# The small decay gates of a five-branch decoder step, made at another place in each layer

**Trace summary.** The page is one execution under the profiler, slowest core; times in us unless marked ns, Lnnn a source line. Parts: engine busy times, 40 slices in busy tenths (PEclk is TensorE's granted clock), DMA queues, the critical chain, the costliest instruction groups (busy, mean ns, idle before and its releaser), DMA issues. The chain is left out here.

```text
span 3000.2 us, 50007 instructions
## 1 busy us (share of the span) xinstructions
PE 2812.5 (94%) x21590; PEld 2672.3 (89%) x21590; DVE 1712.1 (57%) x2622; ACT 975.7 (33%) x1303; POOL 178.2 (6%) x209
## 2 busy tenths in 40 slices
PE   8999989989999999999999899999899999999997
PEld 7988979988889898899999888899798999989997
DVE  1464576666665747344434546765767647564444
ACT  1433342223342332223224233322323424222333
POOL 0000000000000003100000100000000000040000
PEclk9999999999999999999999999999999999999999
DMA  6776544465656557665556754444566564586652
GB/s 202 197 191 183 149 133 109 113 165 158 180 145 177 147 157 214 182 177 172 155 152 191 212 169 129 119 113 135 150 179 169 151 188 134 151 243 176 172 152 85
DMA packets 831004, 485.77 MB, mean 162 GB/s; under 512 B 25988, under 2 KB 812676, under 8 KB 829794
## 3 DMA queue, kind: packets, MB, share of 16 engines
q1 hardware_dynamic: 808880, 407.72, 50.3%
q0 software_dynamic: 20448, 68.92, 7.3%
q10 hardware_dynamic: 1456, 5.93, 0.6%
HBM read 466.28 MB, written 16.47 MB: 161 GB/s over the span
## 5 line engine op out<-in xcount | busy, mean ns | idle before, releaser
L638 PE MATMUL mb<-xsplit,wsplit 128*128 128x264 f32 (+1 forms) x5312 | 1576.8, 297 | 34.0 <-DVE wsplit L1504 26.8
L639 PE MATMUL mb<-xsplit,wsplit 128*128 128x264 f32 (+1 forms) x5312 | 1525.7, 287 | 0.0
L640 PE MATMUL mb<-xsplit,wsplit 128*128 128x264 f32 (+1 forms) x5312 | 1523.6, 287 | 0.0
L638 PEld LDWEIGHTS mb<-xsplit,wsplit 128*128 128x128 f32 (+1 forms) x5312 | 1017.7, 192 | 64.8 <-issue 41.6
L639 PEld LDWEIGHTS mb<-xsplit,wsplit 128*128 128x128 f32 (+1 forms) x5312 | 1018.0, 192 | 4.7
L640 PEld LDWEIGHTS mb<-xsplit,wsplit 128*128 128x128 f32 (+1 forms) x5312 | 1012.3, 191 | 1.1
L1504 DVE TENSOR_TENSOR wsplit<-ring,wsplit 128x1024 fp32r<-128x1024 f32 (+2 forms) x664 | 776.7, 1209 | 202.7 <-ACT wsplit L1234 190.1
L1234 ACT ACTIVATE wsplit<-ring 128x1024 fp32r<-128x1024 f32 (+2 forms) x664 | 662.9, 1043 | 140.3 <-PE mb L640 114.3
L1261 ACT ACTIVATE gbuf<-mb 128x264 f32<-128x264 f32 x160 | 62.6, 391 | 852.2 <-PE mb L640 827.2
L654 PE MATMUL mb<-work,bring 128*128 128x264 f32 x1280 | 310.6, 385 | 0.0
L1534 DVE TENSOR_TENSOR gbuf<-gbuf,mb 128x264 f32<-128x264 f32 x128 | 54.8, 428 | 403.8 <-PE mb L654 401.7
(11 more groups left out here) (474 smaller groups left out, 2095.8 us busy)
## 6 DMA issues: line engine op xcount, KB each, us to landing
ring<-in_w_in_dram SPq DMA_DIRECT2D x592, 512.0 KB, 4.8
bring<-in_w_branch_dram SPq DMA_DIRECT2D x160, 256.0 KB, 3.6
ring<-in_w_out_dram SPq DMA_DIRECT2D x64, 512.0 KB, 4.6
ring<-in_w_mem_kv_dram SPq DMA_DIRECT2D x32, 512.0 KB, 3.6
work<-in_cache_mem_k_dram POOLq DMA_DIRECT2D x16, 512.0 KB, 5.7
work<-in_cache_mem_v_dram POOLq DMA_DIRECT2D x16, 512.0 KB, 5.0
work<-in_state_gdn_dram POOLq DMA_DIRECT2D x8, 512.0 KB, 5.3
out_s_gdn_dram<-work POOLq DMA_DIRECT2D x8, 512.0 KB, 4.4
```

What stands on the lines that cost most here:

```text
L638: pe.matmul(bank[0:n, 0:T], wh, ah, start=first, stop=False)
L639: pe.matmul(bank[0:n, 0:T], wh, al, start=False, stop=False)
L640: mm = pe.matmul(bank[0:n, 0:T], wl, ah, start=False, stop=last)
```

**Starting point.**

| what | value |
|---|---|
| time, median of 3 runs | 3005.4 us (2998.86 to 3008.38) |
| span of the profiled execution | 3000.2 us |
| TensorE (PE) busy | 2812.5 us, 94% of the span |
| VectorE (DVE) busy | 1712.1 us, 57% |
| ScalarE (ACT) busy | 975.7 us, 33% |
| PE waiting for a wsplit half from DVE (L638), whole span | 26.8 us in 26 waits |
| PE waiting for the gates' masks from DVE (L845), whole span | 7.4 us in 2 waits |
| mean granted TensorE clock | 0.971 |

**Computes.**

```python
(..., gdn_a, gdn_b, ..., mem_q, mem_z, gate_pre) = split_in(x @ p['w_in'])
...
beta = jax.nn.sigmoid(gdn_b.astype(jnp.float32))
g = -jnp.exp(p['gdn_a_log'].astype(jnp.float32)) * jax.nn.softplus(gdn_a.astype(jnp.float32) + p['gdn_dt_bias'])
o_a, new_gdn = gated_delta_chunked(q_a, k_a, heads(gv), g, beta, s_gdn)
...
log_a = -LRU_C * r * jax.nn.softplus(-lam.astype(jnp.float32))
...
logits = jnp.einsum('bthd,bmhd->bhtm', q, mk).astype(jnp.float32) * HEAD_DIM ** -0.5
prob = jax.nn.softmax(logits, axis=-1).astype(mv.dtype)
return jnp.einsum('bhtm,bmhd->bthd', prob, mv)
```

**Patch.** In every layer the three groups of the gates' operations, on VectorE, ScalarE and TensorE, move ahead. VectorE's first three operations stand behind the second `stream(2)`, ahead of the computation of the page numbers; the others stand behind it and ahead of the copies of the memory keys' rows. ScalarE's operations stand two chunks before the attention. TensorE's four transposes and one product stand between `attend(0)` and `sample_attend(0)`, and VectorE's two copies of their results ahead of its part of `sample_attend(0)`. The products go to banks 2 and 3 of `bb` instead of 0 and 1, and the three scratch rows of the gates are rows 1 to 3 of `tmpA` instead of 0 to 2.

```diff
--- before.py
+++ after.py
@@ -394,7 +394,7 @@
         hit, cnt, thr = sm(7), sm(7), sm(7)
         prefix, numU = sm(1).bitcast(U32), sm(1).bitcast(U32)
         n88 = sm(IH, NB)
-        zT, spn, msk = (tmpA[0:NB, i_, :] for i_ in range(3))
+        zT, spn, msk = (tmpA[0:NB, i_ + 1, :] for i_ in range(3))
         sln = spl = sm(CPS)
         spe, sle = spn, sln
         gate_mask, egs = msk[:, 0:128], msk[:, 128:144]
@@ -834,18 +834,18 @@
                     stream(2)
                     pe.wait_ge(sem.stored, ready(l, MQ))
                     attend(0, H(MQ), mkT, mvr)
-                    pe.wait_ge(sem.stored, ready(l, MZ))
-                    sample_attend(0, MQ)
-
-
-                    stream(1)
                     pe.wait_ge(sem.small_e, base.small_e + 1)
                     for kind, src in enumerate((zT, abT)):
                         for t in range(2):
-                            pe.transpose(bb[:, 0, (2 * kind + t) * 8:(2 * kind + t + 1) * 8],
+                            pe.transpose(bb[:, 2, (2 * kind + t) * 8:(2 * kind + t + 1) * 8],
                                          src[:, t * P:(t + 1) * P], id8)
-                    mm = pe.matmul(bb[:, 1, 0:2 * IH * NB], ones[0:NB, :], gate_mask, start=True, stop=True)
+                    mm = pe.matmul(bb[:, 3, 0:2 * IH * NB], ones[0:NB, :], gate_mask, start=True, stop=True)
                     mm.then_inc(sem.gt_mm, 1)
+                    pe.wait_ge(sem.stored, ready(l, MZ))
+                    sample_attend(0, MQ)
+
+
+                    stream(1)
                     pe.wait_ge(sem.gt_ok, base.gt_ok + 1)
 
 
@@ -1311,6 +1311,16 @@
                     params(l)
                     stream(2 * CPS)
                     stream(2)
+                    ahead()
+                    act.wait_ge(sem.small_a, base.small_a + 1)
+                    act.activation(spe, spn, ACT.Exp, scale=-1.0)
+                    act.activation(sle, sln, ACT.Exp, scale=-1.0)
+                    ch(act.activation(negA, cols[:, 1:2], ACT.Exp))
+                    act.activation(spe, spe, ACT.Ln, bias=1.0)
+                    act.activation(sle, sle, ACT.Ln, bias=1.0)
+                    act.activation(abT, abT, ACT.Sigmoid).then_inc(sem.small_b, 1)
+                    act.wait_ge(sem.small_c, base.small_c + 1)
+                    act.activation(egs[:, 0:8], zT[:, NP:T], ACT.Exp).then_inc(sem.small_d, 1)
                     stream(2)
 
                     def attend(n):
@@ -1339,17 +1349,6 @@
                     attend(0)
                     sample_attend(0, KS)
 
-                    ahead()
-                    act.wait_ge(sem.small_a, base.small_a + 1)
-                    act.activation(spe, spn, ACT.Exp, scale=-1.0)
-                    act.activation(sle, sln, ACT.Exp, scale=-1.0)
-                    ch(act.activation(negA, cols[:, 1:2], ACT.Exp))
-                    act.activation(spe, spe, ACT.Ln, bias=1.0)
-                    act.activation(sle, sle, ACT.Ln, bias=1.0)
-                    act.activation(abT, abT, ACT.Sigmoid).then_inc(sem.small_b, 1)
-                    ahead()
-                    act.wait_ge(sem.small_c, base.small_c + 1)
-                    act.activation(egs[:, 0:8], zT[:, NP:T], ACT.Exp).then_inc(sem.small_d, 1)
                     stream(1)
                     stream(1)
                     stream(1)
@@ -1652,6 +1651,13 @@
                     dve.wait_ge(sem.param_cols, base.param_cols + 1)
                     stream(2)
 
+                    ahead()
+                    dve.wait_ge(sem.stored, last_stored(l, lambda c: c[0] == "narrow"))
+                    lam = qT[:, :, 0]
+                    v(dve.tensor_scalar(zT, abT, cols[:, 0:1], None, ALU.add))
+                    v(dve.scalar_tensor_tensor(spn, zT, -1.0, zT, ALU.mult, ALU.max))
+                    dve.scalar_tensor_tensor(sln, lam, -1.0, lam, ALU.mult, ALU.max).then_inc(sem.small_a, 1)
+
                     of_all = work[:, 0:P].rearrange("p (b g) -> p b g", b=NB)
                     mine = work[:, P:P + NPG]
                     v(dve.tensor_tensor(of_all, ptB[:, :].rearrange("p (b g) -> p b g", b=NB), bc(tb("page_of"), NPG), ALU.mult))
@@ -1662,6 +1668,22 @@
                     v(dve.tensor_scalar(goff[:, 8:9], tb("piece"), float(l * n_pool * 8), None, ALU.add))
                     v(dve.tensor_scalar(goff[:, 0:8], goff[:, 0:8], 8.0, goff[:, 8:9], ALU.mult, ALU.add))
                     dve.tensor_copy(pagesU[:, :], goff[:, 0:8]).then_inc(sem.pages_ok, 1)
+                    dve.wait_ge(sem.small_b, base.small_b + 1)
+                    v(dve.scalar_tensor_tensor(zT, zT, 0.0, spn, ALU.max, ALU.add))
+                    v(dve.tensor_scalar(negA, negA, -1.0, None, ALU.mult))
+                    v(dve.tensor_scalar(zT, zT, negA, None, ALU.mult))
+                    v(dve.tensor_scalar(sp4, lam, -1.0, 0.0, ALU.mult, ALU.max))
+                    v(dve.tensor_tensor(sp4, sp4, sln, ALU.add))
+                    v(dve.tensor_scalar(sn4, sp4, -LRU_C, None, ALU.mult))
+                    dve.tensor_scalar(sp4, sp4, LRU_C, None, ALU.mult).then_inc(sem.small_c, 1)
+                    dve.wait_ge(sem.small_d, base.small_d + 1)
+                    v(dve.tensor_copy(egs[:, 8:16], abT[:, NP:T]))
+                    for k in range(2):
+                        mm = dve.tensor_tensor(gate_mask[:, 64 * k:64 * k + 64].rearrange("p (r b) -> p r b", r=IH),
+                                               bh(egs[:, 8 * k:8 * k + 8], IH), bc(id8, NB), ALU.mult)
+                        if k == 0:
+                            v(mm)
+                    mm.then_inc(sem.small_e, 1)
                     for t in range(2):
                         dve.wait_ge(sem.rows_mm, base.rows_mm + t + 1)
                         ahead()
@@ -1752,32 +1774,11 @@
 
                     attend(0)
                     dve.wait_ge(sem.stored, ready(l, MZ))
+                    dve.wait_ge(sem.gt_mm, base.gt_mm + 1)
+                    v(dve.tensor_copy(gbt.rearrange("p k t r -> p (k t r)"), bb[:, 2, 0:32]))
+                    dve.tensor_copy(egb.rearrange("p k h b -> p (k h b)"), bb[:, 3, 0:128]).then_inc(sem.gt_ok, 1)
                     sample_attend(0)
 
-                    dve.wait_ge(sem.stored, last_stored(l, lambda c: c[0] == "narrow"))
-                    lam = qT[:, :, 0]
-                    v(dve.tensor_scalar(zT, abT, cols[:, 0:1], None, ALU.add))
-                    v(dve.scalar_tensor_tensor(spn, zT, -1.0, zT, ALU.mult, ALU.max))
-                    dve.scalar_tensor_tensor(sln, lam, -1.0, lam, ALU.mult, ALU.max).then_inc(sem.small_a, 1)
-                    dve.wait_ge(sem.small_b, base.small_b + 1)
-                    v(dve.scalar_tensor_tensor(zT, zT, 0.0, spn, ALU.max, ALU.add))
-                    v(dve.tensor_scalar(negA, negA, -1.0, None, ALU.mult))
-                    v(dve.tensor_scalar(zT, zT, negA, None, ALU.mult))
-                    v(dve.tensor_scalar(sp4, lam, -1.0, 0.0, ALU.mult, ALU.max))
-                    v(dve.tensor_tensor(sp4, sp4, sln, ALU.add))
-                    v(dve.tensor_scalar(sn4, sp4, -LRU_C, None, ALU.mult))
-                    dve.tensor_scalar(sp4, sp4, LRU_C, None, ALU.mult).then_inc(sem.small_c, 1)
-                    dve.wait_ge(sem.small_d, base.small_d + 1)
-                    v(dve.tensor_copy(egs[:, 8:16], abT[:, NP:T]))
-                    for k in range(2):
-                        mm = dve.tensor_tensor(gate_mask[:, 64 * k:64 * k + 64].rearrange("p (r b) -> p r b", r=IH),
-                                               bh(egs[:, 8 * k:8 * k + 8], IH), bc(id8, NB), ALU.mult)
-                        if k == 0:
-                            v(mm)
-                    mm.then_inc(sem.small_e, 1)
-                    dve.wait_ge(sem.gt_mm, base.gt_mm + 1)
-                    v(dve.tensor_copy(gbt.rearrange("p k t r -> p (k t r)"), bb[:, 0, 0:32]))
-                    dve.tensor_copy(egb.rearrange("p k h b -> p (k h b)"), bb[:, 1, 0:128]).then_inc(sem.gt_ok, 1)
                     stream(1)
                     dve.wait_ge(sem.gt_ok, base.gt_ok + 1)
```

More of the change, by code:

```diff
@@ L836, in _ @@
                     attend(0, H(MQ), mkT, mvr)
+                    pe.wait_ge(sem.small_e, base.small_e + 1)
+                    for kind, src in enumerate((zT, abT)):
+                        for t in range(2):
+                            pe.transpose(bb[:, 2, (2 * kind + t) * 8:(2 * kind + t + 1) * 8],
+                                         src[:, t * P:(t + 1) * P], id8)
+                    mm = pe.matmul(bb[:, 3, 0:2 * IH * NB], ones[0:NB, :], gate_mask, start=True, stop=True)
+                    mm.then_inc(sem.gt_mm, 1)
                     pe.wait_ge(sem.stored, ready(l, MZ))
@@ L841, in _ @@
                     stream(1)
-                    pe.wait_ge(sem.small_e, base.small_e + 1)
-                    for kind, src in enumerate((zT, abT)):
-                        for t in range(2):
```

(4 more changed lines are left out.)

**Forecast.** TensorE, busy 94% of the span, was taken to set the time. Per layer 6.5 + 2.2 - 5.55 = 3.2 us more, about 6 us over two layers, gave 3011 us, range 3002 to 3019.

**After the run.** Run time stayed within half a per cent, up by 0.19%.

The kernel after takes 3007.19 us (median of 19 runs, 3001.06 to 3013.67), the kernel before 3001.45 us (19 runs beside them, 2989.70 to 3009.04). The ratio is 1.0019 with a 95% interval of 1.0011 to 1.0028: 5.7 us slower, within 0.3%. The profiled execution has a span of 3005.0 us and a mean granted TensorE clock of 0.967, against 3000.2 us and 0.971.

A forecast was written before the change was run, and what follows sets the result against it.

The forecast's parts named there:

- The sum: Per layer: 6.5 us logits' wait plus 2.2 us behind the attention less 5.55 us gained, 3.2 us more.
- that last gain: Whole kernel, if the logits' wait were hidden: two layers save 6.7 us and the clock loss, about 2995 us; faster 0.09.
- The gain at the old place: Behind the samples' part: the index rotation follows the streamed products directly, saving TensorE 5.55 us a layer.
- The round trip at the new place: Behind the attention: 1.83 us for transposes, product and copies, some 0.4 us for two query operations; 2.2 us a layer.
- The wait at the logits: At the attention's logits: they share banks with the delayed memory keys' row copies and wait about 6.5 us a layer.
- The step that failed: Between the row copies: the second waits for the first one's store and ends at about 140.0 instead of 131.92.
- the slower outcome that the prediction named: Later key store takes 3 us more, clock loss exceeds the one removed by 2 us: about 3021 us; slower 0.34.
- The clock: At gates and logits: about 2.3 us lost at the rotation goes, the clock falls at the logits instead; roughly cancels.

**Why the prediction was right, and which of its terms were not.**

The prediction was 3011 us, 0.2% or 6 us above before, and no change by the 0.3% bound. Measured: 3007.19 us against 3001.45 us beside it, 5.7 us (3.3 to 8.4) slower. The side and the total came out, and so did the mechanism at both places. The sum did not: with the sizes measured in layer 0 its terms, 3.46 + 1.82 - 5.70, give -0.4 us a layer and not the 3.2 us forecast. That the total was met is in part luck.

**The main cause.** Making the gates early keeps VectorE from copying the memory keys' rows, and the first logits of the attention, which use the same PSUM banks, wait for these copies: 3.46 and 3.61 us, once a layer. That uses up what was gained at the gates' old place. Three runs show it. With the chain still early but its tail behind the row copies the kernel took 2996.02 us, 0.9977 of before (0.9966 to 0.9988), without any wait at the logits. With the changed order kept and only a second staging area, so that the second copy waits for no store, it took 2996.99 us, 0.9983 (0.9972 to 0.9993), with waits of 0.5 us. With the copies delayed about as long in the old kernel, by idle work and with the gates unmoved, it took 3015.41 us, 1.0034 (1.0022 to 1.0047). So the delay costs some 10 to 13 us, and the early gates without it give 5 to 7 us. The prediction put that last gain at some 10 us (2995 against 3005.4 us).

**The gain at the old place: right.** 5.55 us a layer were forecast between the last streamed product and the index rotation. In layer 0 the way from the samples' last transpose to the rotation fell from 11.68 to 5.98 us, 5.70 us, and layer 1 agrees within 0.02 us.

**The round trip at the new place: right.** Forecast were 2.2 us a layer behind the attention, for the gates' products and two copies ahead of the queries. They take 1.82 us in layer 0, of it 1.08 us of waiting.

**The wait at the logits: right in kind, too large.** Forecast were 6.5 us, measured 3.46. The first row copy slid as forecast, to 133.07 (132.9 was said). The step that failed added the store's old duration of 5.64 us; VectorE waited 2.88 us for it. Before, weights were loaded beside the store; at its new place nothing is. In this kernel VectorE's splits free the weights' buffers, and with the gate chain ahead of the copies VectorE made no split between 125.29 and 137.23; the weight transfers stopped by 130, some 4 us before TensorE stood. Three stretches show it: between the copies before; after, while TensorE was still busy; and after, between the copies (us, PE, PEld, DVE, ACT, POOL, clock granted, DMA share, GB/s):

```profile
125.60:131.20 5.60, 5.60 (x49) 5.60 (x48) 0.00 (x0) 2.28 (x3) 0.71 (x1) 1.00 0.73 218
```

```profile
130.00:133.80 3.80, 3.80 (x33) 3.78 (x32) 2.77 (x11) 3.20 (x5) 0.00 (x0) 1.00 0.00 0
133.80:136.60 2.80, 0.19 (x2) 0.00 (x0) 0.00 (x0) 2.80 (x5) 0.71 (x1) 1.00 0.24 94
```

The DMA engines were busy for 0.73 of the first and 0.24 of the third, where 94 GB/s are the 256 KB of the store and no more. So the slower outcome that the prediction named, a store that takes 3 us more beside other transfers, turned round: it was beside them before. The Trainium skill, page "DMA: Bandwidth & Descriptors", section "Latency and other measured facts", says that the fixed part of a transfer is mostly the round trip to the memory and shrinks when the memory is less loaded. The two stores go that way; how much of their difference is this fixed part, and how much the sharing of the DMA engines with the weights, no run here separates.

**The clock: it cancelled at the two places, not over the whole span.** The prediction let the clock lost at the logits stand against the clock won at the gates. There that held: the logits' products took 3.50 instead of 1.89 us in layer 0, the rotation runs at a granted clock of 1.00, where a stretch of 6 us had 0.51, and in the stages of both layers from the parameters' transposes to the index rotation TensorE was at 1.2 GHz for 34.1 and 37.5 us in two traces of the kernel before, for 37.5 us in both of the kernel after. So with 0.7 us more of waiting in all (8.6 us before, 9.3 us after) these stages together are only 0.4 to 1.5 us longer. The rest of the 5.7 us is not in them. It lies in the stages behind, where the work is the same: 2552.0 and 2554.8 us before, 2558.3 and 2558.8 us after, with TensorE at 1.2 GHz for 129 and 132 us before, 149 and 156 us after. The timed runs agree: the mean granted clock is 0.970 in 27 runs of the kernel before and 0.968 in 19 of the kernel after.

The logits' wait doesn't seem to set this later loss. With the copies delayed and the gates unmoved the later stages took 2555.7 us; with the gates early and the long wait away they took 2557.6 us (tail behind the copies) and 2559.2 us (second staging area). In these traces it goes with the gates' new place and not with the wait. But they are single traces, and one of the later stages moved by 6.5 us between two traces of the kernel before. That it is more than chance is not shown, and how the new place would act there stays open.

So the right total came from a wait sized 3 us a layer too large, which stood in for a loss of 3.5 to 6.8 us in stages that the prediction left out of its sum.

**What to carry to other kernels.**

A chain that is moved ahead to hide its latency blocks the engines that carry it, in order, for that latency: before the move, look at what stands behind it on those engines and how much slack that has (here the logits started 1.55 us after the second row copy had ended, against a chain of 8 us). Put the part that waits for another engine behind the work with a deadline, or give that work a second buffer; each of the two turned 5.7 us of loss into 5 to 7 us of gain. And take the duration of a transfer from what is in flight beside it at its new place, not at its old one: an engine that is held up also stops the loads whose buffers it frees.

**What the runs showed of the hardware that was not expected.**

- For the same store of the memory keys' rows, 256 KB, VectorE waited 5.64 us with weights loaded beside it (DMA share 0.73), and 2.86 to 3.03 us with nothing beside it (0.22 to 0.24), in the kernel after and with the copies delayed alone. With the chain's tail behind the copies it waited 4.37 us in layer 0 (0.73) and 6.47 us in layer 1 (0.51): the DMA share over the wait doesn't give its length.
- The mean granted clock over whole executions hides where the loss lies. It was 0.968 both in the kernel after (19 runs) and in the old kernel with delayed copies (10 runs), and TensorE was at 1.2 GHz for 198.6 us in a trace of either. But in the delayed kernel 51.2 us of them are in the stages with the logits and the gates (34.1 and 37.5 us in the kernel before), in the kernel after 37.5 us. And the kernel with the chain's tail behind the copies has the same mean as the kernel before, 0.970 (12 and 27 runs), from 23.9 us there and 142.4 us in the later stages, where the kernel before had 128.7 and 132.3 us.
- A stage of some 1300 us took 1319.14 us in one trace of the kernel before and 1312.67 us in another, with the same work and TensorE's listed waits alike but for one, 7.0 and 5.5 us. TensorE was at 1.2 GHz for 71.7 us in the one and 58.0 us in the other; half of the 13.7 us between them is 6.8 us, close to the 6.5 us by which the stage differs.
